# Delta rule heads: modulation items further apart, their loads ahead of the wait for the inverses, the first pair matrix written ahead of the gate rows

## The diff under test

The order of issue and of execution changes in four places; no arithmetic does. `m0` moves from the second to the first part of the first stage of the inversion, `m1` from the first to the second part of the third, on PE and in ACT's evictions. On the DMA queue, the load of `m1`'s weights is issued ahead of the wait for DVE's block inverses and their write. For head 0, the pair matrix is zeroed and written ahead of the second load of `v` weights and of the gate rows, and is read back behind the gate rows. In the prologue, ACT's `pair_decay(0)` goes behind the first two silus, and DVE's `convolve(1, 0)` ahead of the exponents.

```diff
-  (1, 0): q("qa", 0, 4) + own("v0na"), (1, 1): q("qa", 4, 8) + out("ms") + own("m0") + own("v0nb"),
+  (1, 0): q("qa", 0, 4) + own("v0na") + own("m0"), (1, 1): q("qa", 4, 8) + out("ms") + own("v0nb"),
   (2, 0): q("qb", 0, 4) + own("v1na"), (2, 1): q("qb", 4, 8) + own("v1nb"),
-  (3, 0): q("ka", 0, 4) + own("m1"), (3, 1): q("ka", 4, 8) + (own("mt") if i == FOLDS[0] else []),
+  (3, 0): q("ka", 0, 4), (3, 1): q("ka", 4, 8) + own("m1") + (own("mt") if i == FOLDS[0] else []),
...
@@ SyncE: pairs_out(n) is split into pairs_write(n) and pairs_read(n)
             qk_weights(1)
-            used("v1b", 0)
-            v_weights(1)
             sp.wait_ge(*up("csil_z", 2))
             sp.dma_start(pair16..., Kc[:, 0:MATS * B16]).then_inc(s["nd_out"], 16)
+            sp.wait_ge(*up("nd_out", 16))
+            pairs_write(0)
+            used("v1b", 0)
+            v_weights(1)
             sp.wait_ge(*up("act_g", 8))
             for c in range(NCH):
                 sp.dma_start(grow[...], gcT[...]).then_inc(s["grow_out"], 16)
             sp.wait_ge(*up("grow_out", 16 * NCH))
-            sp.wait_ge(*up("nd_out", 16))
-            pairs_out(0)
+            pairs_read(0)
             for i in range(QK_HEADS):
                 if i + 1 < QK_HEADS:
                     sp.wait_ge(*up("attn_d", i + 1))
                     sp.dma_start(gcrow..., grow[2 * i + 2:2 * i + 4, :].partition_broadcast(P))...
-                inverses_out(i)
                 used("m0", i)
                 mod_weights(i, 1)
+                inverses_out(i)
                 inverses_in(i)
...
@@ ACT, invert(i)
                 natural("v0na", i)
+                mod_row("m0", i)
                 if nxt:
                     raw("qa", n)
                 if i > 0:
                     mean_rows(i - 1)
-                mod_row("m0", i)
...
-                mod_row("m1", i)
                 if nxt:
                     decays(n)
                     raw("ka", n)
+                mod_row("m1", i)
...
@@ ACT, prologue
-            pair_decay(0)
             ...
             square(0)
+            pair_decay(0)
             raw("v0a", 0)
...
@@ DVE, prologue
             convolve(0, 0)
+            convolve(1, 0)
             for name in ("g0a", "g0b", "g1a", "g1b"):
                 exponent(name, 0)
             bounded(0)
-            convolve(1, 0)
```

More of the change, by code:

```diff
@@ L362, in beside @@
             out = lambda name: [(name, i - 1, 0, 1)] if i > 0 else []
-            return {(1, 0): q("qa", 0, 4) + own("v0na"), (1, 1): q("qa", 4, 8) + out("ms") + own("m0") + own("v0nb"),
+            return {(1, 0): q("qa", 0, 4) + own("v0na") + own("m0"), (1, 1): q("qa", 4, 8) + out("ms") + own("v0nb"),
                     (2, 0): q("qb", 0, 4) + own("v1na"), (2, 1): q("qb", 4, 8) + own("v1nb"),
-                    (3, 0): q("ka", 0, 4) + own("m1"), (3, 1): q("ka", 4, 8) + (own("mt") if i == FOLDS[0] else []),
+                    (3, 0): q("ka", 0, 4), (3, 1): q("ka", 4, 8) + own("m1") + (own("mt") if i == FOLDS[0] else []),
                     (4, 0): q("kb", 0, 4) + own("kna"), (4, 1): q("kb", 4, 8) + own("knb"),
@@ L2656, in blocks, with pairs_write @@
                 return slice(B16 * q, B16 * q + w), w
-            def pairs_out(n):
+            def pairs_write(n):
                 sp.wait_ge(*up("nprep", n + 1))
@@ L2663, in pairs_out, with pairs_read @@
                                  NT[x].rearrange("p (m n) -> p m n", m=MATS)[:, :, x]).then_inc(s["nd_out"], 16)
+            def pairs_read(n):
                 sp.wait_ge(*up("nd_out", 16 + 16 * NB16 * (n + 1)))
@@ L2730, in _ @@
                 if i + 1 < QK_HEADS:
-                    pairs_out(i + 1)
+                    pairs_write(i + 1)
+                    pairs_read(i + 1)
                     used("z1b", i)
```

## The program it belongs to

```python
def gated_delta_rule_chunked(q, k, v, beta, g):      # chunks of 64 tokens in the reference
    ...
    m = jnp.einsum('bhnid,bhnjd->bhnij', kb, k) * jnp.where(strict, decay, 0.0)
    rhs = jnp.concatenate([vb, kb * jnp.exp(gc)[..., None]], axis=-1)
    sol = lax.linalg.triangular_solve(m + eye, rhs, left_side=True, lower=True, unit_diagonal=True)
    ...
    _, o = lax.scan(step, s0, xs)                    # state from chunk to chunk

def adaln_params(cond, w_mod, b_mod):                # second block: 1024 x 6144 weights
    return jnp.split(jax.nn.silu(cond) @ w_mod + b_mod, 6, axis=-1)
```

## Baseline

| what | value |
|---|---|
| time, median of 3 runs | 2043.51 us (2036.27 to 2043.71) |
| the profiled execution: its time, its span | 2040.18 us, 2038.4 us |
| mean granted TensorE clock, share of full speed | 0.993 |
| PE busy | 1984.3 us (97%) |
| DVE busy | 1055.9 us (52%) |
| ACT busy | 618.0 us (30%) |
| chain that ended last: PE, DVE, DMA, ACT | 87%, 6%, 4%, 1% |
| of that chain, DMA of `in_w_mod` | 3% |
| q1, share of 16 DMA engines | 26.7% |

### Profiler output for the unedited kernel

The page is one execution under the profiler, slowest core; times in us unless marked ns, Lnnn a source line. Parts: engine busy times, 40 slices in busy tenths (PEclk is TensorE's granted clock), DMA queues, the critical chain, the costliest instruction groups (busy, mean ns, idle before and its releaser), DMA issues.

```text
span 2038.4 us, 30646 instructions
## 1 busy us (share of the span) xinstructions
PE 1984.3 (97%) x12760; PEld 1519.2 (75%) x12760; DVE 1055.9 (52%) x2283; ACT 618.0 (30%) x1263; POOL 0.2 (0%) x4
## 2 busy tenths in 40 slices
PE   8799999999999999999999999999999999999999
PEld 6587787778778886767765575765775688888888
DVE  4565665666663135665563146643477464566522
ACT  4243333333422224444443134322355210000000
POOL 0000000000000000000000000000000000000000
PEclk9899999999999999999999999999999999999999
DMA  5324333333352521111212322110101133333140
GB/s 172 102 84 131 111 110 106 109 117 101 94 145 59 150 78 32 36 34 34 68 41 63 85 87 63 44 43 21 42 21 42 42 93 109 90 96 83 58 134 21
DMA packets 219332, 160.62 MB, mean 79 GB/s; under 512 B 34211, under 2 KB 213307, under 8 KB 218939
## 3 DMA queue, kind: packets, MB, share of 16 engines
q1 hardware_dynamic: 219195, 158.67, 26.7%
HBM read 155.28 MB, written 3.37 MB: 78 GB/s over the span
## 4 chain that ended last, share of the span: by engine, by line
PE 87%; DVE 6%; DMA 4%; ACT 1%; issue 1%; SPq 0%; DVEq 0%; ACTq 0%
PE PS L2808 14%; PE PS L2043 13%; PE PS L2053 7%; PE PS L932 5%; PE PS L1793 4%; PE PS L872 4%; PE PS L1795 3%; PE PS L495 3%; DMA ring<-in_w_mod 3%; PE PS L1798 3%; PE PS L1968 3%; PE PS L472 2%; PE PS L1001 2%; PE PS L914 2%; PE PS L915 2%; PE PS L3017 1%
## 5 line engine op out<-in xcount | busy, mean ns | idle before, releaser
L2808 PE MATMUL PS<-hn_all,ring 128*128 128x264 f32 x1536 | 394.1, 393 | 0.0
L2808 PEld LDWEIGHTS PS<-hn_all,ring 128*128 128x128 f32 x1536 | 280.0, 191 | 49.0 <-issue 7.4
L932 PE MATMUL PS<-big,ring 128*128 128x256 f32 (+1 forms) x384 | 111.8, 450 | 0.0
L932 PEld LDWEIGHTS PS<-big,ring 128*128 128x128 f32 x384 | 72.6, 190 | 36.0 <-issue 29.3
L3414 DVE SCALAR_TENSOR_TENSOR scr<-scr,vecs 128x528 f32<-128x528 f32 x96 | 73.5, 766 | 29.2 <-ACT scr L3141 26.9
L1793 PE MATMUL PS<-ring,hn_all 128*128 128x256 f32 x384 | 88.0, 382 | 0.0
L2043 PE MATMUL PS<-scr 128*128 128x256 f32 x352 | 83.8, 380 | 1.0 <-DVE scr L2530 0.9
L2043 PE MATMUL PS<-hn_all,scr 128*128 128x256 f32 x352 | 83.3, 379 | 0.4 <-DVE hn_all L2538 0.4
L1793 PEld LDWEIGHTS PS<-ring,hn_all 128*128 128x128 f32 x384 | 71.3, 190 | 10.7 <-issue 0.8
L2043 PEld LDWEIGHTS PS<-scr 128*128 128x128 f32 x352 | 66.6, 190 | 11.0 <-DVE scr L2530 2.1
L2043 PEld LDWEIGHTS PS<-hn_all,scr 128*128 128x128 f32 x352 | 66.8, 190 | 9.9 <-DVE hn_all L2538 0.8
(11 more groups left out here) (510 smaller groups left out, 3719.6 us busy)
## 6 DMA issues: line engine op xcount, KB each, us to landing
ring<-in_w_mod SPq DMA_DIRECT2D x24, 1024.0 KB, 7.3
ring<-in_gdn_w_in SPq DMA_DIRECT2D x16, 1024.0 KB, 5.8
ring<-in_w_in SPq DMA_DIRECT2D x12, 1024.0 KB, 5.4
hn_all<-in_w_ffn_in SPq DMA_DIRECT2D x22, 512.0 KB
ring<-in_w_ffn_in SPq DMA_DIRECT2D x22, 512.0 KB, 5.3
ring<-in_gdn_w_in SPq DMA_DIRECT2D x16, 512.0 KB, 5.3
ring<-in_gdn_w_out SPq DMA_DIRECT2D x8, 1024.0 KB, 6.7
ring<-in_mla_w_in SPq DMA_DIRECT2D x8, 1024.0 KB, 5.3
```

The source lines that it names most:

```text
L932: ins = mm(PS[:, MOUT[j % 2], x], wslot(m % 4, P, 16)[:, k, :], oq[:, k, x], start=(k == 0), stop=(k == 15))
L2808: ins = mm(o, wslot(slot_, 256)[:, k, m * P:(m + 1) * P], hn[:, k, b * HALF:(b + 1) * HALF], start=(k == 0), stop=(k == KD - 1))
```

## A guess before measuring

The prediction took PE, busy 97% of the span, as the bound, so time comes only from its idle gaps. Its terms gave 2043.5 - 5 + 22 = 2060.5 us, taken as 2056 us, range 2028 to 2068 us.

## Timing with the edit

The edit cost 1.1% of the run time.

The changed kernel takes 2063.29 us (median of 4 runs, 2058.95 to 2065.77) against 2040.38 us for the kernel before in the same series (4 runs; the first three gave the 2043.51 us above): 22.9 us more, a ratio of 1.0109 with a 95% interval of 1.0096 to 1.0123. It is slower.

What follows compares the result with a forecast made beforehand.

Steps and rivals of the forecast that it cites:

- The direction and the reason: Whole kernel: slower by over 0.5% given 0.48; in later heads 1 MB of weights queues ahead of the inverses' write.
- Head 3, the model of the later heads: In head 3 the inverses come at 311.5 us, PE got there at 309.26: 2.3 us lost, plus 1.7 us slower clock.
- Heads 1 to 7 together: Later heads: five heads lose 4 us each, heads 1 and 7 lose 1 us each, 22 us in all.
- Head 0: Weights go out some 9 us sooner, `m1` waits no more; inverses ready near 85 us; some 4.5 us won.
- The sum: Whole kernel: 2043.5 - 5 + 22 = 2060.5 us, then taken as 2056 us.
- some heads may lose less than head 3: Later heads: the reason given for taking 2056 us instead of the summed 2060.5 us.
- The way to the other side: DMA queue shares engines, write slips through, nearly all `m1` waits go: 2031 us; faster by over 0.5% given 0.25.

## Afterwards

### Why the prediction was right, and where it was off

The main cause: the 1 MB load of `m1`'s weights was put in front of the 72 KB write of the block inverses, and that write begins the longer chain. The time from the write's issue to the first issue of its return went from 3.48 to 6.90 us on average in heads 1 to 7, and PE's wait for the inverses from 0.3 to 28.1 us in eight heads. With the write alone put back first the kernel took 2027.8 us; with the swap alone made in the kernel before it took 2060.5 us, against 2038.8 us. The swap makes the whole loss, and it also undoes a gain of 11 us that the rest of the change brings.

- *The direction and the reason*: the prediction said that the later heads lose because the small write comes to stand behind the load. Right, as those two runs show.
- *Head 3, the model of the later heads*: the prediction had the first inverse product 2.3 us later, and 1.7 us of slower clock. From the first product of head 2 to that of head 3 the kernel took 71.95 us before and 76.62 us after, 4.7 us more against 4.0. The missing part is idle time: PE waited 3.64 us where it had waited 0.71, so 2.9 us more and not 2.3. The sum had one landing of 1.75 us, the time from the write's issue to its return, and none for the return itself, which took 1.53 us from its last issue.
- *Heads 1 to 7 together*: 22 us were predicted, 22.4 us measured, 10.1 us of them idle and 12.2 us longer busy time (five heads at 2.3 and 1.7 us are 11.5 and 8.5). The clock is the cause of the second part: with the gaps filled with unused matmuls, the rest of PE's work in these heads fell from 511.4 to 499.0 us, as before the change, where it had been 499.2 us.
- *Head 0*: a gain of 4.5 us was predicted, 2.2 us were measured. `m1` was to wait no more, but its weights, behind 528 KB of gate rows, landed only 7.7 us after their issue, and PE waited 4.4 us; that did no harm, since it waited 7.05 us more for the inverses. Those came 2 us later than reckoned, because the write took 3.78 us to its return. In the other kernels' head 0 it took 1.6 to 1.8 us, with the load first as well, so the 2 us belong to this one execution. Seven of the write's packets moved 1.2 us behind the others there, after a 16 KB packet of instructions that took 1.6 us; that it held them up is likely, not shown.
- *The sum*: the terms gave a loss of 17 us, 22 less 5, and 2060.5 us. The forecast was lowered by another 4.5 us, to 2056 us, because "some heads may lose less than head 3". This step had no row behind it, and it failed: heads 2 to 6 lost 18.4 us where 20 were counted, but heads 1 and 7 lost 1.1 and 2.8 us where 1 us each was counted, and the measured time is 2063.3 us. The 17 us were themselves 5.9 us short of the 22.9: 2.8 us are head 0, 2.2 us came up behind the heads. That 2060.5 us lies only 2.8 us below the measured time is luck: the sum started from 2043.5 us, the median of three runs, and with the fourth run that is 2040.4 us.
- *The way to the other side*, in which the small write slips through beside the weights, did not happen, not even on two queues: with the load on ACT's queue and 1.15 us ahead the write took 5.92 us on average to its return, 4.34 us when it was also moved ahead of the gate rows, and in head 3 of that last kernel next to nothing of it moved before 0.79 MB of the load had.
- *What the swap hid*: the prediction saw no gain in moving `m0` earlier and `m1` later but the end of `m1`'s waits. With the write first, the moved items end these waits in heads 1 to 7, and the kernel gains 0.6%. In head 3 the load then has 8.2 us from its issue to the start of `m1`, where it had 6.3 us before, 0.7 of them PE's wait. Of the 13.1 us that the profiled execution is shorter, 8.9 are idle time of heads 1 to 7 and 3.5 come in head 0 or ahead of it. That gain was there to be had without the swap. With the load first the moved items gain nothing (2063.3 us with them, 2060.5 us without), since PE then waits for the inverses all the same.

On queues, the Trainium skill's page "DMA: Bandwidth & Descriptors", section "Queues, rings and completion order", says that SyncE and ACT each have one ring on the same 16 engines, that an engine takes descriptors of one ring in order, that it changes between rings packet by packet, and that the increment of a semaphore lands only after every earlier write of that engine, across its queues. The first part agrees with the 3.48 and 6.90 us within one queue. Between two queues, the change from ring to ring would let the small write through soon; the 5.92 and 4.34 us do not agree with that. The last part, on completion, does not account for them either: with the load 1.19 us ahead on ACT's queue and nothing large ahead on SyncE's own, SyncE's queue moved a single packet, under 0.01 MB, in the 2.5 us behind the write's issue, while the load moved 0.79 MB, so the write's data was late and not only its completion. Why is not shown.

### What to carry to other kernels

Before a large prefetch is issued earlier, see what small transfer it overtakes: the one that begins the longest chain goes first, and a prefetch with slack goes behind it. To give a prefetch room, move what frees its buffer earlier and its consumer later, as `m0` and `m1` were here, rather than its issue ahead of something urgent. Putting the prefetch on a second queue does not by itself take it out of the way.

### What the runs showed of the hardware that was not expected

- In the changed kernel, waits of PE of 1.9 to 4.6 us close behind `m1` were followed by matmuls at a lower clock in heads 1 to 6 (levels of 1.2 and 2.4 GHz): the eight behind the first inverse product took 2.96 to 3.82 us instead of 1.98 us. Over seven heads this cost 12.2 us of busy time. It does not follow from the length of the wait alone: a wait of 1.9 us in head 7 had no such effect, and with the swap alone, where eight projection matmuls stand between `m1` and the wait, waits of 1.9 to 3.4 us had it in two of six heads.
- Unused matmuls in the gaps gave the 12.2 us back, but at 3.83 us a head they were longer than most gaps, and only 3.4 us of that was left as gain in these heads.
- Two DMA queues were less independent than two queues suggest. An issue 0.27 us behind the write or 0.07 us ahead of it, on another engine's queue, was the difference between 3.74 and 6.32 us for a 72 KB write. With the load issued 1.19 us ahead on the other queue, the write's data moved last.
